# A weight ring of 19 pieces, half buffers for the results, and pieces sent early in a fused attention and MoE kernel

## The diff under test

- The ring has 19 pieces; the two new slots take the place of y_hi/y_lo and of act_g, act_h, act_T and others, which move or shrink. y_hi and y_lo hold one half (512 columns) at a time, except in the last pair; act_g, act_h and act_T are single instead of double; the upper half of xs is single.
- Pieces 0 to 5 are issued from the end of attention on, between the last weight granules; the load of x2 comes later.
- The first gather is made in halves of 128 slots (one pair each) instead of 256.
- `y_out` and `scatter` are interleaved by half: the first scatter half stands before the gather, the second y_out after `h`, the second scatter after `hT_out`. On DVE the gather copy moves behind the copy of hT.
- Pieces 19 and 20 are loaded in halves of two pieces each, the first halves after half of `gu` of pair 0.
- Some semaphores are merged.

```diff
-RAW_SLOTS, PART_SLOTS, PIECES = 4, 3, 17
+RAW_SLOTS, PART_SLOTS, PIECES = 4, 3, 19
...
     plain("slots", 0)
+    plain("info", 1)
+    plain("pick_half", 0, 0)
     s.append(("compact_low", 0, 1, 1, None))
-    plain("info", 1)
-    plain("pick", 0)
-    for j, bank in enumerate((5, 6, 2, 3)):
-        step("gather", 0, j, bank)
+    for j in range(2):
+        step("gather_half", 0, j, 5 + j)
+    plain("pick_half", 0, 1)
+    plain("weights", 0)
     for p in range(PAIRS):
...
         if p == 0:
-            plain("weights", 0)
             plain("info", 2)
+            for j in range(2):
+                step("gather_half", 1, j, 5 + j)
             step("rows", 0, 0, 7)
...
+        if p:
+            plain("back", p - 1)
+            plain("y_out", p - 1, 0)
         plain("gu_rest", p)
         if p:
-            plain("y_out", p - 1)
-            plain("back", p - 1)
+            plain("scatter", p - 1, 0)
...
         plain("silu", p)
         plain("h", p)
+        if p:
+            plain("y_out", p - 1, 1)
...
-        if pl < 2 or more:
+        gathers = pl < 2 or more
+        if gathers:
             q = 2 * g + 1 + pl // 2
+            outs = []
             for j in range(2 * (pl % 2), 2 * (pl % 2) + 2):
+                outs.append(("gather_out", q, j, ring[0], None))
                 ring_step("gather", q, j)
-        if p:
-            plain("scatter", p - 1, 0)
-        plain("hT_out", p)
+            plain("hT_out", p)
+            s.extend(outs)
+        if not gathers:
+            plain("hT_out", p)
         if p:
             plain("scatter", p - 1, 1)
...
+                    early = i - FIRST[C_BR + 3] + 1
+                    if early == 5:
+                        sp.wait_ge(br_add, 6)
+                    if 1 <= early < 6:
+                        load_piece(early)
+                    elif early == 6:
+                        load(x2[:, :, :], io["xtok"], s_x2)
...
                 elif kind == "attention_done":
                     sp.wait_ge(u_v, NU)
-                    load(x2[:, :, :], io["xtok"], s_x2)
+                    sp.wait_ge(br_add, 3)
+                    load_piece(0)
                 elif kind == "residual" and i == 0:
                     sp.wait_ge(mt_ready, 8)
-                    for c in range(12):
+                    for c in range(6, 12):
                         load_piece(c)
...
-                if c < 6 * PAIRS - 4:
+                if c in (PIECES, PIECES + 1):
+                    if c == PIECES:
+                        for half in range(2):
+                            sp.wait_ge(gu_half, half + 1)
+                            cols = slice(1024 * half, 1024 * half + 1024)
+                            for b in (c, c + 1):
+                                part, e = b % 6 // 2, 2 * (b // 6) + b % 2
+                                load(piece[b % PIECES][:, cols], io["wexp"][e, :, 2048 * part + 1024 * half:2048 * part + 1024 * half + 1024], piece_in[b % PIECES])
+                elif c < 6 * PAIRS - 4:
...
                 elif what == "y_out":
-                    act.wait_ge(sc_ready, 2 * a)
-                    for n in range(2):
-                        act.wait_ge(dn_ready, a + (n if a == PAIRS - 1 else 0) + 1)
-                        act.activation(y_hi[:, 512 * n:512 * n + 512], ps[:, 5 + n, :], ACT.Copy).then_inc(yhi_ready, 1)
+                    act.wait_ge(sc_ready, 2 * a + (j if a < PAIRS - 1 else 0))
+                    act.wait_ge(dn_ready, a + (j if a == PAIRS - 1 else 0) + 1)
+                    act.activation(y_parts(a, j)[0], ps[:, 5 + j, :], ACT.Copy).then_inc(yhi_ready, 1)
...
+                elif what == "gather_half":
+                    pe.wait_ge(pick_ready, a + 1)
+                    pe.wait_ge(xg_lo_ready, j + 1)
+                    for k2 in range(4):
+                        k = 4 * j + k2
+                        for x in (xg_hi, xg_lo):
+                            ins = mm(ps[:, b0, P * k2:P * k2 + P], x[:, k * P:(k + 1) * P], pick[:, P * a:P * a + P], start=x is xg_hi, stop=x is xg_lo, **kw)
+                    ins.then_inc(gather_done, 1)
```

More of the change, by code:

```diff
@@ L329, in moe_schedule @@
         plain("down", p)
-    plain("y_out", PAIRS - 1)
     plain("back", PAIRS - 1)
-    plain("scatter", PAIRS - 1, 0)
-    plain("scatter", PAIRS - 1, 1)
+    for n in range(2):
+        plain("y_out", PAIRS - 1, n)
+        plain("scatter", PAIRS - 1, n)
     plain("acc_out", NG - 1)
@@ L459, in program @@
         pT = at("pT", [P, 2, 256], o_work + 21 * KB)
-        o_piece = [o_z + 8 * KB * i for i in range(12)] + [o_raw + (16 + 8 * i) * KB for i in range(3)] + [o_h + (8 + 8 * i) * KB for i in range(2)]
+        o_piece = [o_z + 8 * KB * i for i in (9, 10, 11, 4, 5, 3, 0, 1, 2, 6, 7, 8)] + [o_raw + (16 + 8 * i) * KB for i in range(3)] + [o_h + (8 + 8 * i) * KB for i in range(2)] + [o_ot, o_z + 96 * KB]
         piece = [at(f"piece{i}", [P, 2048], o_piece[i]) for i in range(PIECES)]
         wgu_o = [at(f"wgu_o{i}", [P, 6144], o_z + 24 * KB * i) for i in range(2)]
-        y_hi = at("y_hi", [P, D], o_z + 96 * KB, F32R)
-        y_lo = at("y_lo", [P, D], o_z + 100 * KB, F32R)
+        y_hi = at("y_hi", [P, 512], o_raw + 12 * KB, F32R)
+        y_lo = at("y_lo", [P, 512], o_raw + 14 * KB, F32R)
         xrow = [at(f"xrow{i}", [P, D], o_z + (104 + 4 * i) * KB) for i in range(2)]
@@ L470, in program, with xs @@
                  for t in range(T)] for n in range(2)]
-        xs = at("xs", [P, 2, KT, 256], o_raw)
+        xs_low = at("xs_low", [P, 2, KT // 2, 256], o_raw)
+        xs_high = at("xs_high", [P, KT // 2, 256], o_raw + 8 * KB)
+        def xs(q, k):
+            return xs_low[:, q % 2, k, :] if k < KT // 2 else xs_high[:, k - KT // 2, :]
         neg_ident = at("neg_ident", [P, P], o_z + 111 * KB, F32R)
@@ L485, in program @@
         assert CONST["ownbatch"][0] + N_CONST2 <= CONST["decay_s"][0]
[L486 to L491, removed]
+        behind_const2 = (CONST["ownbatch"][0] + N_CONST2 + 7) // 8 * 8
+        assert behind_const2 + 3 * DE <= CONST["rev4"][0]
+        act_g, act_h, act_T = (at(name, [P, DE], o_const + 4 * (behind_const2 + DE * i)) for i, name in enumerate(("act_g", "act_h", "act_T")))
+        back = at("back", [P, 2, P], o_ot + 10 * KB, F32R)
+        back_a = at("back_a", [P, P], o_const + 4 * CONST["upper"][0])
+        back_b = logc
         wr = at("wr", [P, KT, 36], o_const + 4 * CONST["decay_s"][0])
@@ L528, in program @@
         gate_ready, br_mul, br_add, mt_ready, mt_hi, mt_evac, x2_ready, ss2_ready, rstd2_ready = (sem(n) for n in ("gate_ready", "br_mul", "br_add", "mt_ready", "mt_hi", "mt_evac", "x2_ready", "ss2_ready", "rstd2_ready"))
-        x2t_ready, x2t_even, x2t_odd, lg_ready, route_in, route_exp, taken_ready, rank_ready, info_in = (sem(n) for n in ("x2t_ready", "x2t_even", "x2t_odd", "lg_ready", "route_in", "route_exp", "taken_ready", "rank_ready", "info_in"))
+        x2t_lg_ready, x2t_even, x2t_odd, route_in, route_exp, taken_ready, rank_ready, info_in = (sem(n) for n in ("x2t_lg_ready", "x2t_even", "x2t_odd", "route_in", "route_exp", "taken_ready", "rank_ready", "info_in"))
         rows_ready, rows_out, xhi_ready, xparts_ready, pick_ready, gather_done, xs_even, xs_odd, gu_ready = (sem(n) for n in ("rows_ready", "rows_out", "xhi_ready", "xparts_ready", "pick_ready", "gather_done", "xs_even", "xs_odd", "gu_ready"))
@@ L559, in program, with y_parts @@
         I32 = mybir.dt.int32
+        def y_parts(a, n):
+            if a == PAIRS - 1 and n:
+                return xg_hi[:, 512:1024], xg_lo[:, 512:1024]
+            return y_hi[:, :], y_lo[:, :]
         def piece_of(e, part):
@@ L573, in wait_piece @@
         def wait_piece(pe, c):
-            pe.wait_ge(piece_in[c % PIECES], 16 * (c // PIECES + 1))
+            pe.wait_ge(piece_in[c % PIECES], 16 * (c // PIECES + 1 + (c >= PIECES and c % PIECES < 2)))
         def rsqrt(dve, chain, out, x, n):
@@ L618, in program @@
         chunk_of = [c for c in range(len(CHUNKS)) for _ in range(FIRST[c], FIRST[c + 1])]
-        Z_OF = {C_RQK: 0, C_RV: 1, C_RG: 2, C_FQ: 3, C_FK: 4, C_FV: 5, C_MQ: 6}
-        GATE_SLOT = [3, 4, 6, 0, 1, 2]
+        Z_OF = {C_FQ: 0, C_FK: 1, C_RV: 2, C_RG: 3, C_RQK: 4, C_FV: 5, C_MQ: 6}
+        GATE_SLOT = [0, 1, 6, 4, 2, 3]
         TURN_BANK = [6, 7, 6, 7, 6, 7, 3, 4]
@@ L645, in program @@
         NGROUP = group_of(NU - 1) + 1
-        rqk, rv, rg, fq, fk, fv, mq = (z[:, i, :, :] for i in range(7))
+        rqk, rv, rg, fq, fk, fv, mq = (z[:, Z_OF[c], :, :] for c in (C_RQK, C_RV, C_RG, C_FQ, C_FK, C_FV, C_MQ))
         POSTED = {C_MK: 1, C_RQK: 2, C_RG: 3, C_FQ: 4, C_FK: 5, C_MQ: 6}
@@ L720, in route_group @@
         def route_group(dve, chain):
-            dve.wait_ge(lg_ready, 1)
+            dve.wait_ge(x2t_lg_ready, KT + 1)
             L = v(r_l, 36)
@@ L799, in overflow_weights, with xs_of @@
             chain(dve.tensor_tensor(over, r_member[:, :, 0, 0:32], r_member[:, :, 1, 0:32], ALU.add))
```

(90 more changed lines are left out.)

50 lines of the change are left out of this document (25 added, 25 removed).

## What the kernel has to compute

```python
x = x + merged @ w_out                       # merged: three gated branches
h = rmsnorm(x, g_norm2)
oh_g = one_hot(argmax(h @ w_rg + b_rg), 4)   # one of 4 groups
p_sel = sum(softmax(h @ w_rg + b_rg) * oh_g)
le = (h @ w_re + b_re).reshape(-1, 4, 8)     # 8 experts in each
top_v, top_i = top_k(einsum('tge,tg->te', le, oh_g), 2)
w_exp = sum(one_hot(top_i, 8) * (softmax(top_v) * p_sel)[..., None], axis=1)
for g in range(4):
    a = einsum('td,edf->tef', h, w_g[g])
    u = einsum('td,edf->tef', h, w_u[g])
    out += einsum('tef,efd->td', silu(a) * u * comb[:, g, :, None], w_d[g])
return x + out
```

## Baseline

| what | before |
|---|---|
| median of 3 runs | 661.24 us |
| profiled execution: time | 660.32 us |
| profiled execution: span | 658.4 us |
| PE busy | 629.8 us (96%) |
| DVE busy / ACT busy | 347.8 / 255.1 us |
| PE: gate and up (L2013), down (L2038) | 114.7, 58.5 us |
| DMA share, GB/s, 360 to 370 us | 0.53, 181 |
| DMA share, GB/s, 370 to 380 us | 0.35, 119 |
| DMA share, GB/s, 380 to 390 us | 0.59, 183 |
| DMA share, GB/s, 420 to 460 us | 0.97, 381 |
| a piece, issue to landing (median) | 19.0 us |
| the first piece issued at | 387.9 us |

### Its profile

How to read it: one execution, slowest core, us unless ns; L and a number is a source line. 1 busy time by engine, 2 the same in 40 slices (tenths; PEclk the granted TensorE clock), 3 DMA queues, 4 the chain that set the end, 5 groups by cost and what they waited for, 6 DMA issues and landing times.

```text
span 658.4 us, 9386 instructions
## 1 busy us (share of the span) xinstructions
PE 629.8 (96%) x3493; PEld 419.7 (64%) x3493; DVE 347.8 (53%) x739; ACT 255.1 (39%) x483; POOL 125.6 (19%) x139
## 2 busy tenths in 40 slices
PE   5999999998999999999999999999999999999995
PEld 3887888877888776778777878754433443343431
DVE  4649347995357565754456754565433434324312
ACT  5673343336324555565944234332221212221200
POOL 0017525664000410010000010012301311210311
PEclk9999999999999999999999999999999999999999
DMA  8975432364222833203967379999999999999993
GB/s 321 398 279 184 149 130 96 115 215 169 89 73 97 296 129 128 98 33 130 347 216 290 110 270 429 393 368 383 428 426 425 428 427 423 428 427 426 426 419 117
DMA packets 35808, 176.67 MB, mean 268 GB/s; under 512 B 4224, under 2 KB 4496, under 8 KB 23088
## 3 DMA queue, kind: packets, MB, share of 16 engines
q1 hardware_dynamic: 32784, 164.87, 63.5%
q0 software_dynamic: 2976, 11.16, 4.7%
HBM read 167.48 MB, written 9.06 MB: 268 GB/s over the span
## 4 chain that ended last, share of the span: by engine, by line
PE 73%; issue 9%; ACT 5%; SPq 4%; DMA 4%; DVE 4%; POOL 0%; POOLq 0%; ACTq 0%; DVEq 0%
PE banks L1649 13%; PE banks L1651 13%; PE banks L1650 13%; PE banks L2013 12%; PE banks L2038 7%; SPq L822 4%; DMA piece<-in_wexp 4%; PE banks L1997 2%; ACT z L1100 1%; PE banks L1852 1%; ACT w_hi L980 1%; PE banks L1931 1%; PE banks L1818 1%; DVE xs L1417 1%; DVE act_T L1445 1%
## 5 line engine op out<-in xcount | busy, mean ns | idle before, releaser
L1214 DVE TENSOR_TENSOR w_lo<-raw,w_hi 128x1024 fp32r<-128x1024 f32 (+1 forms) x81 | 128.3, 1595 | 74.4 <-ACT w_hi L980 74.1
L1649 PE MATMUL banks<-w_hi,hT_hi 128*128 128x512 f32 x312 | 124.6, 399 | 2.4 <-ACT z L1007 1.8
L1651 PE MATMUL banks<-w_hi,hT_lo 128*128 128x512 f32 x312 | 121.7, 390 | 0.0
L1650 PE MATMUL banks<-w_lo,hT_hi 128*128 128x512 f32 x312 | 121.6, 390 | 0.0
L980 ACT ACTIVATE w_hi<-raw 128x1024 fp32r<-128x1024 f32 x79 | 83.5, 1057 | 90.8 <-PE banks L1651 86.3
L2013 PE MATMUL banks<-piece,xs 128*64 128x512 f32 x512 | 114.7, 593 | 1.2 <-DMA piece<-in_wexp 0.7
L2013 PEld LDWEIGHTS banks<-piece,xs 128*64 128x64 f32 x512 | 38.4, 137 | 73.5 <-issue 70.0
L1649 PEld LDWEIGHTS banks<-w_hi,hT_hi 128*128 128x128 f32 x312 | 58.6, 188 | 15.7 <-issue 3.0
L1651 PEld LDWEIGHTS banks<-w_hi,hT_lo 128*128 128x128 f32 x312 | 58.6, 188 | 12.6
L1650 PEld LDWEIGHTS banks<-w_lo,hT_hi 128*128 128x128 f32 x312 | 58.7, 188 | 11.2
L2038 PE MATMUL banks<-piece,act_T 128*64 128x512 f32 x256 | 58.5, 598 | 1.3 <-DVE act_T L1445 0.2
(11 more groups left out here) (345 smaller groups left out, 945.1 us busy)
## 6 DMA issues: line engine op xcount, KB each, us to landing
piece<-in_wexp SPq DMA_DIRECT2D x92, 1024.0 KB, 19.0
raw<-in_wstream SPq DMA_DIRECT2D x79, 512.0 KB, 4.0
foxc<-in_foxc POOLq DMA_DIRECT2D x8, 512.0 KB, 4.7
memv<-in_memc SPq DMA_DIRECT2D x8, 512.0 KB, 4.8
memk<-in_memc SPq DMA_DIRECT2D x8, 512.0 KB, 5.0
piece<-in_wexp SPq DMA_DIRECT2D x8, 512.0 KB, 21.0
xT<-in_xT SPq DMA_DIRECT2D x1, 1536.0 KB, 10.9
xtok<-in_xtok SPq DMA_DIRECT2D x1, 1536.0 KB, 8.0
```

What stands on the lines that cost most here:

```text
L1214: dve.tensor_tensor(w_lo[:, i % PART_SLOTS, cols], raw[:, i % RAW_SLOTS, cols], w_hi[:, i % PART_SLOTS, cols].bitcast(F32), ALU.subtract). ...
L1649: mm(out, xh, wh, start=start, stop=False, skip_group_check=True)
L1650: mm(out, xh, wl, start=False, stop=False, skip_group_check=True)
L1651: return mm(out, xl, wh, start=False, stop=stop, skip_group_check=True)
```

## Measured

The edit hardly moved the run time (+0.28%).

The changed kernel took 662.82 us (median of 20 runs, 662.32 to 664.84) against 660.84 us for the kernel before: a ratio of 1.0028, with a 95% interval of 1.0019 to 1.0038. It is slower by 0.3%.

A forecast was written before the change was run, and what follows sets the result against it. The prediction took TensorE to bound the kernel before, with DMA as full in the expert stage. It summed 661.24 - 2.5 (weights) - 0.8 (opening) + 0.6 (last two pairs) = 658.5 us, range 655.5 to 662.0.

The forecast's parts named there:

- the one on the steady loop: Steady loop of pairs: the same matmuls remain, so the cost is nothing, or 0.1 us a pair.
- the way to the other side: Every pair: single half buffers put y_hi, y_lo, second scatter in series; 0.5 us each, ending at 666 us; slower given 0.11.
- The opening, 0.8 us won: Opening: half gathers start pair 0 earlier and act_T's copy precedes gather copies; extra gather matmuls cost some; 0.8 us won.
- Waits for weights, 2.5 us won: Gate and up of pairs 14 and 15: PE's waits for weights, 1.8 and 0.8 us more, go; 2.5 us won.
- Early pieces, taken with the two slots as up to 14.8 us off DMA's end: Weight loading: six pieces sent while DMA is about half idle, plus two slots, end DMA up to 14.8 us earlier.
- The last two pairs, 0.3 us lost each: Last two pairs, without gather: second half of y waits for the first scatter; about 0.3 us lost each, 0.6 in sum.

## Looking back

### Why the prediction was wrong

The forecast was 658.5 us, a gain of 2.7 on the 661.24 that it started from; measured were 662.82 us, a loss of 2.0 against 660.84.

**The main cause.** The results of a pair now pass through a buffer of one half. The second half's copy on ACT (y_hi) may start only when TensorE's first scatter matmuls have read the first half; then ACT takes 0.60 us and DVE 0.69 (y_lo), and the second scatter and `down` stand behind them. From the end of gate and up to `down` a plain pair takes 2.81 us instead of 2.52. Over pairs 1 to 13 that is 174.24 us (453.93 to 628.17) instead of 170.26 (452.45 to 622.71): 4.0 us lost. Shown from both sides: the half buffers and the new order alone, put into the kernel before, gave 662.95 us, and the changed kernel with whole buffers (and one ring slot less) gave 658.76, which is close to the 658.5 that had been forecast for the change as it stands.

The step that failed is the one on the steady loop: "the same matmuls remain; nothing, or 0.1 us a pair". The matmuls did remain, but the second half of the buffer had been given up for room in SBUF, and the chain that this makes was not added up: the first scatter, y_hi, y_lo and the hand-overs between them, 2.15 us from the first scatter to the second. TensorE's own work in between (scatter, gather, transpose) takes 1.66 us: that is the distance of the two scatters with whole buffers (563.26 to 564.92). Of the 0.49 us that are missing 0.1 comes back, because `down` then no longer waits for act_T behind the second scatter (0.66 us from there instead of 0.76). The prediction named this very chain as the way to the other side, at 0.5 us a pair; the size is 0.3 (0.39 by the buffers, less the 0.1 that the earlier copy of act_T gives). The two copies' durations stood in the profile of the kernel before: 0.60 us on ACT, 0.69 on DVE.

Term by term, between the two profiles:

| stretch | before | after | difference |
|---|---|---|---|
| start of pair 0 | 437.01 | 438.03 | +1.02 (of it +2.18 clock, -1.16 half gathers) |
| pair 0 | 15.44 | 15.90 | +0.46 |
| pairs 1 to 13 | 170.26 | 174.24 | +3.98 |
| pair 14 | 14.24 | 13.26 | -0.98 |
| pair 15 up to its down | 9.75 | 9.78 | +0.03 |
| down of pair 15 to the end | 11.70 | 11.79 | +0.09 |

The sum is 4.6 us, 658.4 to 663.0. Without the clock it is 2.4, and the medians give 2.0. In the prediction's terms: -0.7 at the opening, +4.0 in the loop (forecast as nothing), -2.5 for the weights, +1.6 in the last two pairs.

- **The opening, 0.8 us won:** right. The gathers in halves start pair 0 1.16 us earlier (435.85 us in the changed kernel with whole buffers, whose opening is the same and ran at full clock), and pair 0 itself takes 0.46 longer: 0.7 won. The 0.46 are 0.94 net for the second half gather less 0.48 for the earlier copy of act_T, since pair 0 took 14.96 us where the kernel before got the new order alone.
- **Waits for weights, 2.5 us won:** the waits did go (1.8 us in pair 14, 0.8 in pair 15), but the ring and the early pieces, the reason given, were not needed for it: the kernel before with half buffers and the new order alone, 17 slots and late pieces, has none of these waits either. There TensorE reached pair 14 3.2 us later (625.94 instead of 622.71) and no longer caught up. With TensorE fast again (whole buffers, 18 slots, early pieces) 1.8 us of them are back: gate and up of the last two pairs take 7.96 and 7.76 us instead of 6.97. They are no more than that although TensorE is there 1.8 us sooner than in the kernel before (620.95), so the weights had moved forward too, their end from 646.0 to 643.8 us. The early pieces are 0.6 of this; whether the added slot is the rest, no run shows.
- **Early pieces, taken with the two slots as up to 14.8 us off DMA's end:** in fact 2.8 with ring and all; and with whole buffers, early or late issue gave 658.76 and 658.50 us. DMA spent the head start standing idle, 410 to 415 us with no byte moved: twelve slots were free and filled, and the others lay under weight granules and activations that TensorE used until 417.8 us or later.
- **The last two pairs, 0.3 us lost each:** right mechanism, size 0.8. They have no gather to hide behind. Before, 2.02 us from the end of gate and up to `down` in pair 15 (644.69 to 646.70); now 2.81 (648.40 to 651.21). Over the two pairs that takes away 1.6 of the 2.5 us that the weights gave back there.

### What to carry to other kernels

Before a buffer is halved, write down the chain from the first read of the first half to the first read of the second (here 0.77 us until ACT may start, then 0.60, 0.69 and a hand-over, 2.15 in all) and set it against the work that the bounding engine has in between (1.66); a shortfall of 0.3 us a pair, net, outweighs two ring slots. Write down the other chains over the same stretch as well: here the one through the activation sets a floor of 2.02 us, so moving work out of the stretch stops paying there. Data sent ahead helps only as far as there are free places for what comes behind it: look for the first transfer whose place is still in use, for that is where a head start is lost. And when a wait for weights vanishes, check whether the weights came sooner or the consumer later.

### What the runs showed of the hardware that was not expected

**A scatter between two runs of 64-column matmuls costs more than its own time.** One more scatter placed so, in the changed kernel with the first scatter moved between the two halves of gate and up, cost 0.24 us a pair beyond the 0.58 us that it takes elsewhere. The first of two 512-column scatter matmuls takes 0.34 us to the next instruction when it follows gate and up (568.35 to 568.69 in the changed kernel), 0.23 when it follows the gather (565.66 to 565.89 in the kernel before); but behind the transposes, which have 128 columns like itself, it takes 0.31 to 0.33 too, so a change of width is not the only thing that can bring this. The Trainium skill, TensorEngine Tiling (Array Packing), section Key Properties, says that a change of tiling mode drains TensorE. The trace agrees in sign: about 0.1 us for each of two more changes. It can't show that a drain is what takes the time.

**Half clock in some executions.** Two windows of the profiled execution of the changed kernel (busy of PE, PEld, DVE, ACT, POOL, then the granted clock, DMA share, GB/s):

```profile
422.00:423.00 1.00, 1.00 (x7) 1.00 (x7) 0.49 (x3) 0.18 (x1) 0.00 (x0) 0.50 1.09 377
...
428.00:429.00 1.00, 1.00 (x4) 0.41 (x2) 0.02 (x1) 0.60 (x1) 0.00 (x0) 0.62 0.97 410
```

The granted clock goes from 1.00 to 0.50 (2.4 to 1.2 GHz) just before 422 us (0.97 from 421 to 422 us), while TensorE runs the router's matmuls of 36 columns, and is back before 429 us (0.62 from 428 to 429, 1.00 behind it). The same instructions in the profiled kernel before ran at 1.00 throughout. Pair 0 starts 2.18 us later for it than with whole buffers, where the opening is the same and the clock stayed up. It is not the change's doing as far as these runs go: of 29 runs of the kernel before, the ten with a mean clock of 0.991 to 0.993 took 662.0 to 664.0 us and those at 0.996 or more 659.8 to 660.7. In the profiled execution with the late pieces the clock was down for part of the same stretch (0.79 from 421 to 429 us). What sets it off is open; no run was made for it.
